# A transformer block on one core: order of the first loads, and the first norm tile by tile through GpSimd

**Profiler page.** How to read it: one execution, slowest core, us unless ns; L and a number is a source line. 1 busy time by engine, 2 the same in 40 slices (tenths; PEclk the granted TensorE clock), 3 DMA queues, 4 the chain that set the end, 5 groups by cost and what they waited for, 6 DMA issues and landing times.

```text
span 1869.8 us, 23411 instructions
## 1 busy us (share of the span) xinstructions
PE 1763.6 (94%) x8235; PEld 1420.5 (76%) x8235; DVE 1395.0 (75%) x1246; ACT 1088.7 (58%) x1004; POOL 553.9 (30%) x438
## 2 busy tenths in 40 slices
PE   5999999999898969999999999999999999999992
PEld 4877668888774747788888888888888888888872
DVE  4434562345424758899999999999999999999994
ACT  4134563334224226777777777777677677677762
POOL 4002321000000007353343344344334335335321
PEclk9999999999999969999999999999999999999996
DMA  8221223236220428999999999999999999999983
GB/s 309 89 91 57 80 79 130 91 113 214 101 93 17 171 79 327 336 368 381 383 368 378 387 375 377 386 367 381 384 368 383 383 371 379 383 373 375 382 310 108
DMA packets 111062, 501.36 MB, mean 268 GB/s; under 512 B 9365, under 2 KB 9434, under 8 KB 78154
## 3 DMA queue, kind: packets, MB, share of 16 engines
q1 hardware_dynamic: 98752, 459.30, 63.9%
q0 software_dynamic: 10784, 36.46, 7.7%
q10 hardware_dynamic: 1482, 5.01, 0.7%
HBM read 478.40 MB, written 22.34 MB: 268 GB/s over the span
## 4 chain that ended last, share of the span: by engine, by line
PE 88%; issue 3%; DVE 3%; POOL 2%; ACT 2%; DMA 2%; ACTq 0%; DVEq 0%; SPq 0%; POOLq 0%
PE ps L1823 35%; PE ps L1843 18%; PE ps L1484 7%; PE ps L1485 7%; PE ps L1486 7%; POOL slot_table L679 2%; PE ps L1607 2%; PE ps L1609 2%; PE ps L1611 2%; PE ps L1812 1%; PE ps L1792 1%; PE ps L1801 1%; PE ps L1634 1%; PE ps L1675 1%; PE ps L1742 1%
## 5 line engine op out<-in xcount | busy, mean ns | idle before, releaser
L1306 DVE TENSOR_TENSOR wlo<-raw,whi 128x2048 fp32r<-128x2048 f32 x380 | 851.3, 2285 | 69.6 <-ACT whi L964 69.5
L964 ACT ACTIVATE whi<-raw 128x2048 fp32r<-128x2048 f32 x380 | 717.7, 1913 | 149.9 <-PE ps L1823 145.9
L641 POOL TENSOR_TENSOR mark<-ident 1x1 f32<-1x1 f32 x32 | 289.0, 9031 | 321.0 <-ACT ybuf L986 321.0
L1823 PE MATMUL ps<-whi,xhi 128*128 128x512 f32 x1024 | 285.5, 401 | 1.9 <-DVE wlo L1306 1.7
L1823 PE MATMUL ps<-wlo,xhi 128*128 128x512 f32 x1024 | 276.1, 392 | 0.0
L1823 PE MATMUL ps<-whi,xlo 128*128 128x512 f32 x1024 | 275.0, 390 | 0.0
L1056 DVE TENSOR_TENSOR wlo<-raw,whi 128x2048 fp32r<-128x2048 f32 x52 | 117.8, 2290 | 163.2 <-ACT whi L725 163.2
L1823 PEld LDWEIGHTS ps<-wlo,xhi 128*128 128x128 f32 x1024 | 193.9, 189 | 40.9
L1823 PEld LDWEIGHTS ps<-whi,xlo 128*128 128x128 f32 x1024 | 193.3, 189 | 40.4
L1823 PEld LDWEIGHTS ps<-whi,xhi 128*128 128x128 f32 x1024 | 190.9, 189 | 43.6 <-DVE wlo L1306 1.9
L1843 PE MATMUL ps<-whi,ahi 128*128 128x512 f32 x512 | 164.8, 403 | 0.0
(11 more groups left out here) (319 smaller groups left out, 2480.3 us busy)
## 6 DMA issues: line engine op xcount, KB each, us to landing
raw<-in_w_gu SPq DMA_DIRECT2D x256, 1024.0 KB, 8.6
raw<-in_w_down SPq DMA_DIRECT2D x128, 1024.0 KB, 7.3
raw<-in_w_in SPq DMA_DIRECT2D x14, 1024.0 KB
raw<-in_w_gate SPq DMA_DIRECT2D x8, 1024.0 KB
raw<-in_w_xkv SPq DMA_DIRECT2D x8, 1024.0 KB
raw<-in_w_attn_up SPq DMA_DIRECT2D x4, 1024.0 KB
raw<-in_w_out SPq DMA_DIRECT2D x4, 1024.0 KB
raw<-in_w_xq SPq DMA_DIRECT2D x4, 1024.0 KB
```

What stands on the lines that cost most here:

```text
L641: g.tensor_tensor(mark[:, 0:1], ident[0:1, 0:1], ident[0:1, 1:2], ALU.add)
L964: s.activation(whi[:, m % RING, :], raws[m % RAWS], ACT.Copy).then_inc(hi_done, 1)
L1306: v_.tensor_tensor(wlo[:, m % RING, :], raws[m % RAWS], whi[:, m % RING, :].bitcast(F32), ALU.subtract).then_inc(lo_done, 1)
L1823: mm = t_.matmul(ps[:, n, :], a[:, k, :], w[:, slot, n * 512:(n + 1) * 512], start=False, stop=k == KT - 1 and a is xlo)
```

**Starting point.**

| what | value |
| --- | --- |
| time, median of 3 | 1871.88 us (1868.95 to 1874.86) |
| the profiled execution | 1871.53 us, span 1869.8 us |
| TensorE matmul busy | 1763.6 us, 94% |
| VectorE, ScalarE, GpSimd busy | 75%, 58%, 30% |
| chain that ended last | PE 88%, issue 3%, VectorE 3%, DMA 2% |
| DMA over the span | 501.36 MB, mean 268 GB/s |

**Task.**

```python
def rms_norm(x, g):
    xf = x.astype(jnp.float32)
    y = xf * lax.rsqrt(jnp.mean(xf * xf, axis=-1, keepdims=True) + EPS)
    return (y * g.astype(jnp.float32)).astype(x.dtype)

def reference(x, mem, norm_mix_g, w_in, ...):
        h = rms_norm(x, norm_mix_g[l])
        proj = h @ w_in[l]
...
```

**Change tried.** The load queue no longer waits for the vectors before the first weight unit. GpSimd computes the mean and the power -0.5 of each token tile's sum of squares as soon as that sum is there, and issues its small loads after the fourth tile. VectorE scales each tile when its own factor is ready. The Newton helper stays in use for later norms.

```diff
@@ block.sync
-            sp.wait_ge(vecs_in, 16 * len(VEC_ROWS))
-
@@ block.gpsimd
+            g.memset(mhalf[:, :], -0.5).then_inc(const_step, 1)
+            pool.wait_ge(const_step, 3)
+            for t in range(TT):
+                pool.wait_ge(sq_done, t + 1)
+                g.tensor_scalar(stat[:, NORM_X, t:t + 1], stat[:, NORM_X, t:t + 1], 1.0 / D, EPS, ALU.mult, ALU.add
+                                ).then_inc(mean_ready, 1)
+                pool.wait_ge(mean_ready, t + 1)
+                g.tensor_tensor(stat[:, NORM_X, t:t + 1], stat[:, NORM_X, t:t + 1], mhalf[:, :], ALU.pow
+                                ).then_inc(rstd_ready, 1)
+
             pool.dma_start(relrow[:, :, :].rearrange("p b h -> p (b h)"), A["rel_bias"].rearrange(
                 "(a b) h -> a (b h)", a=1).broadcast_to([P, E * HEADS])).then_inc(rel_in, 16)
...
-            g.memset(mhalf[:, :], -0.5).then_inc(const_step, 1)
-            pool.wait_ge(const_step, 3)
             load_bias(0)
             mask_bias(0)
@@ block.vector
-            norm(NORM_X, range(TT), lambda t: x_raw[:, t, :], lambda t: x_raw[:, t, :])
+            for t in range(TT):
+                dve.wait_ge(rstd_ready, t + 1)
+                v_.tensor_scalar(x_raw[:, t, :], x_raw[:, t, :], stat[:, NORM_X, t:t + 1], None, ALU.mult
+                                 ).then_inc(norm_ready, 1)
             prep_to(1)
```

More of the change, by code:

```diff
@@ L354, in build @@
             sem(n) for n in ("sq_done", "norm_ready", "turned", "turn_hi", "turn_lo"))
+        mean_ready, rstd_ready = sem("mean_ready"), sem("rstd_ready")
         lam_dots, lam_exp = sem("lam_dots"), sem("lam_exp")
```

**Estimate beforehand.** The wait for the first weights, no engine, bounds the start: second unit at 15.5 us plus 5.3 us starts dense work at 20.8 instead of 27.0 us, saving 6.2 us; forecast 1865.7 us, range 1861 to 1870.5 us.

**Outcome.** Change in run time: -0.43%.

The changed kernel takes 1863.57 us (median of 8 runs, 1861.2 to 1865.65), the kernel before 1871.43 us beside it. The ratio is 0.9957, 95% interval 0.9946 to 0.9967: 7.9 us less, faster by 0.43%. The forecast was 1865.7 us.

What follows compares the result with a forecast made beforehand.

Steps and rivals of the forecast that it cites:

- The failed step: At the kernel's start, the load queue holds the first weight unit back until 9.14 us, when the gain vectors have landed.
- The sum: First packets at 2.3 us, 10.9 us of tokens and two weight units, up to 3.5 us more: second unit at 15.5 us.
- a margin: Up to 3.5 us added to 13.2 us for the landing and for the third and fourth weight units sharing the queue.
- The 5.3 us from there to the first dense matmul: From the second weight unit's landing to the dense work: 5.3 us, so a start near 20.8 us.
- The norm: Ahead of the evacuation: transposes take 6.61 us from near 10.7 us, end near 17.3 us; weights still release the evacuation.
- The bias preparation: On GpSimd: slides by some 10 us, but attention needs it only after 110 us.
- To the end: From the dense work on, TensorE carries 88% of the chain, so the 6.2 us should reach the end nearly whole.
- The bad case: At the start: weight packets crowd out tokens and vectors, dense work near 30 us, 1875 us; slower had chance 0.04.

**Why the prediction was right in direction and size, and wrong about the part that pays.**

**The main cause.** GpSimd's eight small loads, issued at the start, shared the DMA engines with the tokens and the first weights. With them put back to the front in the changed kernel, their queue took 32.8% of the engines' time from 2 to 15 us, the second 1 MB unit of weights was used at 21.30 us instead of 14.57 us, the dense work (the first matmuls with weights) began at 26.60 us instead of 19.87 us, and the whole gain was gone (ratio 1.0005, 0.9994 to 1.0015). Moving them behind the squares in the kernel before, and nothing else, began the dense work at 22.32 us instead of 27.01 us (ratio 0.9980, 0.9967 to 0.9994).

**The failed step: what bounds the start.** The prediction said that the load queue is held back until 9.14 us by its wait for the gain vectors. The time was right, the weight of it was not. Taking that wait away alone let the loads be issued 6.4 us earlier and brought the second unit 1.0 us earlier, and the time showed no change (ratio 0.9999, 0.9989 to 1.0010, which leaves room for 1 us); putting it back into the changed kernel cost 1.1 us of the dense start. Transfers filled the engines for most of the time that the queue waited: in the changed kernel those of tokens and weights took 81.3% of the engines' time from 2 to 11 us with the wait put back and 96.8% without it. Built up part by part, the 7.14 us are 4.7 us for the small loads, 1.3 us when the norm goes through GpSimd on top (22.32 to 20.99 us) and 1.1 us for the wait (20.99 to 19.87 us). Even the 1.3 us come through the weights and not the transposes: with the norm through GpSimd the small loads go out at 11.88 us instead of 10.46 us, and the second unit is used at 15.69 us instead of 17.02 us.

**The sum.** It put the second unit at 15.5 us, from the bytes at 386 GB/s and a margin; the unit was used at 14.57 us. The 5.3 us from there to the first dense matmul came out as 5.30 us. The rate of 386 GB/s already assumed an undisturbed queue, so the sum held the small loads' gain without naming it as the main term.

**The norm.** It was forecast to end its transposes near 17.3 us, about with the second split; they ended at 14.89 us, because the vectors came at 7.96 us instead of 9.26 us and the transposes took 5.37 us instead of 6.61 us. The weights release the evacuation, as forecast, with the norm through GpSimd. Without that part they would not: with the Newton norm in the changed kernel ScalarE waited 1.78 us for a transpose and the dense work began at 21.74 us. The bias preparation, expected to slide by some 10 us without harm, began 8.8 us later (17.85 instead of 9.06 us), and TensorE's waits for VectorE in attention, 7.1 us from 120 to 350 us, are the same in both kernels.

**To the end.** The shift was expected to reach the end nearly whole. It did, and grew to 8.12 us by the pooling near 110 us, since TensorE spent 3.2 us instead of 5.3 us of the dense work at half its clock. The prediction left that term out; with 1.0 us for it and 7.14 us for 6.2 us, 1865.7 us becomes about 1863.8 us, and 1863.57 us was measured. That it fits so well is partly luck: with later falls of the clock the shift went through 6.5 us near 190 us and 7.8 us near 490 us.

**The bad case.** Weight packets crowding out tokens and vectors, with the norm ending near 25 us, did not come: the vectors arrived 1.3 us earlier than before although the weights were queued at once.

**Left open.** With the small loads in front 1.89 MB less of tokens and weights had been moved by 15 us, worth 4.9 us at 386 GB/s, but the second unit was 6.7 us later. The other 1.8 us may be engines that ran ahead into the third and fourth unit. The load queue's packets up to the use of the second unit fit that (packets, MB, share of 16 engines), in the changed kernel to 14.57 us, with the small loads in front to 21.30 us:

```profile
q1 hardware_dynamic: 1813, 4.56, 99.3%
```

```profile
q1 hardware_dynamic: 2115, 5.16, 77.4%
```

Tokens and two units are 4.19 MB, so 0.97 MB instead of 0.37 MB had gone to later units; the 0.60 MB between are 1.6 us at 386 GB/s, by estimate. The Trainium skill says that a transfer counts as landed only when every engine has done its share (DMA: Bandwidth & Descriptors, section on why a DMA increments its semaphore by 16). The profile doesn't tell the 16 engines apart, so no run here shows that some of them held the unit up.

**What to carry to other kernels.**

Before moving a wait on a load queue, look at whether the DMA engines are busy while it waits: here it was worth 1 us of the 6.4 us that it held the issue back. Loads that nothing needs soon belong behind those that something waits for, even when they are small and another engine issues them; here 0.67 MB of them took a third of the engines' time, and six broadcasts of 0.30 MB took a quarter. When several chains meet at one engine, early weights show the next chain (here the norm, 1.9 us), so take the parts apart one at a time, compare the start of the work behind them, and look which chain the difference came through.

**What the runs showed that was not expected.**

A stall of GpSimd far from the change makes one stretch about 4 us longer in some of the profiled executions, of which there is one for each kernel. That stretch of the experts, from the issue of the second group of down loads to the third group of gate loads, takes 13.9 us in five of the eight profiled executions (764.38 - 750.48 in the changed kernel) and 18.0 us in three (769.96 - 751.98 with the wait put back). In those three TensorE waits for one row selection by GpSimd. Waits of TensorE, and the timeline of GpSimd and VectorE with the wait put back:

```profile
PE ps L1824 <- POOL sel_gu L638: 7.0, 1, 7.0
```

```profile
744.40 9.72 POOL L638 COPY sel_gu<-pick 96x96 bf16<-96x96 bf16 x1
...
745.12 8.88 DVE L1318 TENSOR_TENSOR wlo<-raw,whi 128x2048 fp32r<-128x2048 f32 x4
...
754.07 0.18 POOL L622 COPY idx_cur<-slots 96x1 int32<-96x1 int32 x1
```

And the same in the changed kernel:

```profile
739.24 0.28 POOL L636 COPY sel_gu<-pick 96x96 bf16<-96x96 bf16 x1
...
743.62 8.88 DVE L1316 TENSOR_TENSOR wlo<-raw,whi 128x2048 fp32r<-128x2048 f32 x4
...
744.17 8.39 POOL L620 COPY idx_cur<-slots 96x1 int32<-96x1 int32 x1 [4.65 <-DMA slots<-slot_table]
```

In both one short copy, just behind the load of the slot table, is drawn out to 8 or 10 us; where it is the selection, TensorE pays, and where it is the index copy, it does not. The copy ends when VectorE's run of four weight splits ends: at 754.12 us behind 754.00 us, and at 752.56 us behind 752.50 us; in all eight executions the two ends are within 0.13 us of each other. So VectorE probably holds GpSimd there, but no run took the splits away, and whether the stall goes with the kernel or with the execution is open too. It is about half as large as the effect of the change, so the start of the dense work tells the parts apart better than the ratios.
